# Computing the own value slice beside the key slice, from units of its own, in a cross-attention decoder layer

**Profile.** The page is one execution under the profiler, slowest core; times in us unless marked ns, Lnnn a source line. Parts: engine busy times, 40 slices in busy tenths (PEclk is TensorE's granted clock), DMA queues, the critical chain, the costliest instruction groups (busy, mean ns, idle before and its releaser), DMA issues.

```text
span 866.8 us, 9391 instructions; the slowest of 8 cores (849.0 to 866.8 us)
## 1 busy us (share of the span) xinstructions
PE 790.9 (91%) x3606; PEld 503.4 (58%) x3606; DVE 662.3 (76%) x743; ACT 563.2 (65%) x698; POOL 5.7 (1%) x14
## 2 busy tenths in 40 slices
PE   3869999999977789999997999999999999999994
PEld 2536656675536678878564566666665444554442
DVE  6648989988776766584877788899878777787775
ACT  5465767857766555573775677777877666666662
POOL 0000000000000000000000000000000000000000
PEclk9979999999999978886887999999999999999997
DMA  8999999999999643599999999999999999999971
GB/s 262 331 327 335 334 338 335 335 336 330 333 332 307 199 166 136 170 316 341 315 341 319 318 333 337 340 323 337 341 336 332 338 340 334 336 333 327 335 275 30
DMA packets 38732, 264.00 MB, mean 305 GB/s; under 512 B 6353, under 2 KB 6993, under 8 KB 7200
## 3 DMA queue, kind: packets, MB, share of 16 engines
q1 hardware_dynamic: 38256, 262.57, 91.0%
q0 software_dynamic: 432, 0.84, 0.4%
HBM read 262.18 MB, written 1.22 MB: 304 GB/s over the span
## 4 chain that ended last, share of the span: by engine, by line
PE 50%; DMA 32%; DVE 10%; ACT 5%; issue 2%; SPq 0%; DVEq 0%; ACTq 0%
PE main L1007 40%; DMA raw<-weights 20%; DMA more_raw<-weights 8%; DVE low L675 5%; DMA raw<-own 5%; ACT high L635 3%; PE scores L1124 2%; PE side L1143 2%; PE main L933 1%; PE scores L1112 1%; DVE folded_sum L697 1%; DVE mem_mixed L811 1%; PE side L1037 1%; PE scores L1102 1%; PE scores L933 1%
## 5 line engine op out<-in xcount | busy, mean ns | idle before, releaser
L675 DVE TENSOR_TENSOR low<-raw,high 128x1024 fp32r<-128x1024 f32 x388 | 452.6, 1220 | 104.4 <-ACT high L635 103.9
L635 ACT ACTIVATE high<-raw 128x1024 fp32r<-128x1024 f32 x388 | 384.6, 1053 | 111.1 <-DMA raw<-weights 85.5
L1007 PE MATMUL main<-high,tokens 128*68 128x512 f32 x896 | 250.7, 403 | 5.8 <-issue 4.7
L1007 PEld LDWEIGHTS main<-high,tokens 128*68 128x68 f32 x896 | 125.4, 142 | 89.0 <-issue 6.5
L1007 PE MATMUL main<-high,hidden 128*68 128x512 f32 x512 | 140.2, 395 | 7.0 <-ACT high L635 6.6
L675 DVE TENSOR_TENSOR more_low<-more_raw,high 128x1024 fp32r<-128x1024 f32 x96 | 112.3, 1220 | 17.8 <-ACT high L635 17.7
L635 ACT ACTIVATE high<-more_raw 128x1024 fp32r<-128x1024 f32 x96 | 95.7, 1053 | 34.4 <-DMA more_raw<-weights 24.4
L1007 PE MATMUL main<-low,tokens 128*68 128x512 f32 x344 | 110.0, 401 | 1.3 <-DVE low L675 0.6
L1007 PEld LDWEIGHTS main<-high,hidden 128*68 128x68 f32 x512 | 68.2, 138 | 60.7 <-ACT high L635 10.8
L1007 PEld LDWEIGHTS main<-low,tokens 128*68 128x68 f32 x344 | 47.7, 141 | 37.1 <-DVE low L675 6.8
L527 ACT ACTIVATE main_out<-main 68x512 f32<-68x512 f32 (+1 forms) x52 | 28.2, 591 | 43.9 <-PE main L1007 43.1
(11 more groups left out here) (136 smaller groups left out, 622.6 us busy)
## 6 DMA issues: line engine op xcount, KB each, us to landing
raw<-weights SPq DMA_DIRECT2D x134, 1024.0 KB, 20.5
raw<-own SPq DMA_DIRECT2D x60, 1024.0 KB, 19.1
more_raw<-weights SPq DMA_DIRECT2D x42, 1024.0 KB, 27.2
more_raw<-own SPq DMA_DIRECT2D x6, 1024.0 KB, 16.2
mem_rows<-mem SPq DMA_DIRECT2D x1, 2048.0 KB, 33.9
cached_keys<-cache_k SPq DMA_DIRECT2D x1, 2048.0 KB, 24.0
cached_values<-cache_v SPq DMA_DIRECT2D x1, 2048.0 KB, 10.7
pool_map<-w_pool SPq DMA_DIRECT2D x1, 1024.0 KB, 27.1
```

Of the source, the lines that this page charges most:

```text
L635: act.activation(high_of(n)[:, cols], raw(n)[:, cols], ACT.Copy).then_inc(high_ready, 1)
L675: return dve.tensor_tensor(ins_out, whole, high.bitcast(F32), ALU.subtract)
L1007: ins = pe.matmul(main_bank(b, c)[0:rows, :], tokens, w[:, kk, 512 * c:512 * c + 512], start=start and x == 0, stop=stop and x == len(pass ...
```

**Old kernel.**

| what | value |
|---|---|
| device time, median of 3 runs | 881.63 us (858.98, 881.63, 905.18) |
| profiled execution, own time | 868.67 us |
| its span, slowest core (core 2) | 866.8 us (cores 849.0 to 866.8) |
| granted TensorE clock, mean of core 2 | 0.936 |
| PE / PE load / DVE / ACT busy | 91% / 58% / 76% / 65% |
| HBM read | 262.18 MB, 304 GB/s over the span |
| chain that ended last, by engine | PE 50%, DMA 32%, DVE 10%, ACT 5%, issue 2% |
| slice products L933, scores L1124, mixing L1143 in 160 to 480 us, busy | 55.9, 32.5, 19.9 us |

**Reference program.**

```python
def _rms(x, g):
    y = x * lax.rsqrt(jnp.mean(x * x, axis=-1, keepdims=True) + EPS)
    return y * g
...
def _mem_kv(mem, g_mem, w_k, w_v):
    m = _rms(mem, g_mem)
    k = (m @ w_k).reshape(Bn, N_MEM, N_XHEADS, XHEAD_DIM)
    v = (m @ w_v).reshape(Bn, N_MEM, N_XHEADS, XHEAD_DIM)
    return k, v

def _cross_attn(h, k, v, w_q, w_o):
    q = (h @ w_q).reshape(Bn, L, N_XHEADS, XHEAD_DIM)
    s = jnp.einsum('blhd,bmhd->bhlm', q, k) / math.sqrt(XHEAD_DIM)
    p = jax.nn.softmax(s, axis=-1)
    o = jnp.einsum('bhlm,bmhd->blhd', p, v).reshape(Bn, L, D_MODEL)
    return o @ w_o

def _layer(x, mem_k, mem_v, ...):
    ...                                   # causal pooling and gated convolution of h @ w_in
    x = x + jnp.concatenate([ya, yb], axis=-1) @ w_out
    x = x + _cross_attn(_rms(x, norm_attn), mem_k, mem_v, w_q, w_o)
    hm = _rms(x, norm_mlp) @ w_up
    x = x + jnp.square(jax.nn.relu(hm)) @ w_down
```

**Patch.** The value slice gets two units of its own ahead of the key slice: the weights' 256 columns of this core, each unit loaded in two pieces. The slice is turned (turn_v) and mixed with the probabilities for its 256 columns of head 0, so v 0 has only the other 256 columns (2 units instead of 4, blocks 256 wide). The key slice is split into high and low and scored directly against the queries of its 256 columns, so the two blocks of stage k for head 0 have one unit each instead of two. There are 240 units. The norm ahead of q comes behind the value slice instead of behind the key slice. The load of the cached values waits for the last prompt scores instead of for the end of v 0, and stands three units earlier in the queue. The cached values are the moving operand of the sample output (512 columns, one head for each 32 rows), which is then copied and turned; the sample scores go through the heads in the inner loop. Lags of several small pieces are changed.

```diff
-STAGES = (("mix", 4, 8), ("out", 2, 8), ("k_slice", 1, 2), ("q", 2, 8), ("k", 8, 2), ("v", 4, 4), ("o", 2, 8),
+STAGES = (("mix", 4, 8), ("out", 2, 8), ("v_slice", 1, 2), ("k_slice", 1, 2), ("q", 2, 8), ("k", 8, 2), ("v", 4, 4), ("o", 2, 8),
           ("up", 8, 8), ("down", 2, 32))
-SLICES = ("k_slice",)
-
-OWN_STAGES = ("k_slice", "q", "k", "v", "o")
+SLICES = ("v_slice", "k_slice")
+
+SLICED = 2
+
+OWN_STAGES = ("v_slice", "k_slice", "q", "k", "v", "o")
...
+            count = whole - 1 if stage == "k" and key_block(b)[0] == 0 else whole // 2 if (stage, b) == ("v", 0) else whole
...
+def own_rows(b):
+
+    stage, j = b
+    n = LAST[b] - FIRST[b] + 1
+    if stage == "v_slice" or b == ("v", 0):
+        return [(OWN_AT["v"] + 2 * i, OWN_AT["v"] + 2 * i + 1) for i in range(n)]
+    if stage == "k":
+        return [(OWN_AT["k"] + 2 * j + 2 - n + i,) for i in range(n)]
+    return [(OWN_AT[stage] + {"q": 8, "v": 4, "o": 8}.get(stage, 0) * j + i,) for i in range(n)]
+
+
+OWN_ROWS = {FIRST[b] + i: rows for b in FIRST if b[0] in OWN_STAGES for i, rows in enumerate(own_rows(b))}
...
 LAG = {
-    "mem": 0, "w_pool": 1, "cache_k": 4, "cache_v": 11, "extra_0": 0, "extra_1": 8, "fold": 2,
+    "split_slice": 3, "turn_v": 2,
+    "mem": 0, "w_pool": 1, "cache_k": 4, "cache_v": 8, "extra_0": 0, "extra_1": 8, "fold": 2,
     "pool_diff": 1, "pool_map": 3, "conv": 0, "gate": 1, "turn_mem": 3, "sample_scores": 2,
     "fold_k": 1, "split_k": 1, "scores": 3, "softmax": 0, "probs": 1,
-    "turn_probs_0": 3, "turn_probs_1": 6, "mem_mix": 1, "fold_v": 1, "sample_out": 1}
-ACT_LAG = {"conv": 4, "fold_out": 1, "sample_out": 4}
+    "turn_probs_0": 4, "turn_probs_1": 4, "mem_mix": 1, "fold_v": 1, "sample_out": 1, "sample_turn": 2}
+ACT_LAG = {"conv": 4, "fold_out": 1}
...
-after(LAST["k_slice", 0], "norm", ATTN)
+after(LAST["v_slice", 0], "norm", ATTN)
+after(LAST["v_slice", 0], "slice_out", 1)
 after(LAST["k_slice", 0], "slice_out", 0)
 after(LAST["o", 1], "norm", MLP)
 after(LAST["down", 1], "norm", FINAL)
-after(LAST["v", 0], "slice_out", 1)
+after(FIRST["q", 0] + LAG["turn_v"], "turn_v")
+after(FIRST["q", 0] + LAG["split_slice"], "split_slice")
...
-                        sp.wait_ge(units_used, LAST["v", 0] + 1)
+                        sp.wait_ge(scored, 4)
...
-                    source = own[OWN_SPLITS.index(n)] if n in OWN_SPLITS else weights[SHARED_SPLITS.index(n)]
-                    sp.dma_start(raw(n), source).then_inc(raw_loaded[slot], 16)
+                    if n in SHARED_SPLITS:
+                        sp.dma_start(raw(n), weights[SHARED_SPLITS.index(n)]).then_inc(raw_loaded[slot], 16)
+                    elif len(OWN_ROWS[n]) == 1:
+                        sp.dma_start(raw(n), own[OWN_ROWS[n][0]]).then_inc(raw_loaded[slot], 16)
+                    else:
+
+                        to = raw(n).rearrange("p (e k n) -> p e k n", e=2, n=SLICE)
+                        cols = slice(0, SLICE) if n <= LAST["v_slice", 0] else slice(SLICE, 2 * SLICE)
+                        for e, row in enumerate(OWN_ROWS[n]):
+                            sp.dma_start(to[:, e, :, :], own[row].rearrange("p (k n) -> p k n", n=HD)[:, :, cols]).then_inc(raw_loaded[slot], 16)
...
+                    elif what == "turn_v":
+                        wait_filled(act, what)
+                        act.activation(VALUES[:, :, :], side(what).rearrange("p (m n) -> p m n", m=MT), ACT.Copy).then_inc(values_kept, 1)
+                    elif what == "split_slice":
+                        act.wait_ge(kv_copied, 2)
+                        act.activation(SLICE_HIGH[:, :, :], KV[0][:, :, :], ACT.Copy).then_inc(slice_high, 1)
...
-                        act.activation(XS[:, :, 0, OWN:T], SAMPLE_OUT, ACT.Copy).then_inc(sample_high, 1)
+                        act.activation(MAIN_OUT[:, 1, :], SAMPLE_OUT, ACT.Copy).then_inc(sample_copied, 1)
+                    elif what == "sample_turn":
+                        act.wait_ge(sample_turned, 1)
+                        act.activation(sample_tokens(0), SAMPLE_TURNED, ACT.Copy).then_inc(sample_high, 1)
...
+                            if b == 0:
+
+                                dve.tensor_copy(FOLDED_SUM[:, 0:SLICED, :], turned(F[:, 0, :], PK, P)[:, 0:SLICED, 0:OWN])
+                                rows = turned(F[:, 0, :], PK, P)[:, SLICED:PK, :].rearrange("p j (a t) -> p j t a", a=2)
+                                dve.tensor_reduce(FOLDED_SUM[:, SLICED:PK, :], rows, AX.X, ALU.add).then_inc(o_summed, 1)
+                            else:
+                                add_rows(0, piece(0)).then_inc(o_summed, 1)
...
+                        if stage == "v_slice":
+                            pe.wait_ge(copied, copies_through(("out", 0)))
+                    if stage == "k_slice":
+                        high, low = (w.rearrange("p (k n) -> p k n", n=P) for w in (high_of(n), low_of(n)))
+                        for k in range(KT):
+                            if k % (KT // HALVES) == 0:
+                                pe.wait_ge(low_ready, HALVES * n + k // (KT // HALVES) + 1)
+                            ins = slice_products(0, i, [high[:, k, :], low[:, k, :]], k, MEMTH[:, k, :], MEMTL[:, k, :])
+                    else:
+                        high, low = (w.rearrange("p (k n) -> p k n", n=SLICE) for w in (high_of(n), low_of(n)))
+                        for kk in range(CH):
+                            k = CH * i + kk
+                            if kk % (CH // HALVES) == 0:
+                                pe.wait_ge(low_ready, HALVES * n + kk // (CH // HALVES) + 1)
+                            for a in range(2):
+                                ins = slice_products(1, a, [w[:, kk, P * a:P * a + P] for w in (high, low)], k, MEMTH[:, k, :], MEMTL[:, k, :])
+                            if i and kk == CH // 2 - 1:
+
+                                sum_squares(ATTN, T)
                     ins.then_inc(units_used, 1)
...
-                        if b == ("v", 0):
-                            pe.wait_ge(pm_split, 4)
-                        elif b == ("o", 0):
-
-                            pe.wait_ge(kv_copied, 2)
-                    if stage == "v":
-                        wide, tiles = 1, 4
-                    else:
-                        wide, tiles = 2, 2
+                        if b == ("q", 0):
+
+                            pe.wait_ge(kv_copied, 1)
+                    wide, tiles, cols = geometry(b)
                     total = {"k": HT, "down": FT}.get(stage, KT)
                     high, low = (w.rearrange("p (k n) -> p k n", k=tiles) for w in (high_of(n), low_of(n)))
+                    skip = SLICED if stage == "k" and key_block(j)[0] == 0 else 0
                     for kk in range(tiles):
-                        k = tiles * i + kk
-                        start, stop = k == 0, k == total - 1
+                        k = tiles * i + kk + skip
+                        start, stop = k == skip, k == total - 1
 
                         if k % PK == 0 and j == 0:
                             if stage in ("mix", "q", "up"):
@@ -984,10 +1068,10 @@
                                 pe.wait_ge(sample_split, 1)
                             elif stage == "down":
                                 pe.wait_ge(hid_split, k // PK + 1)
-                        if stage == "k" and k == 0:
+                        if stage == "k" and k == skip:
                             pe.wait_ge(q_split, key_block(j)[0] + 1)
-                        if stage == "v" and j == 2 and k % PK == 0:
-                            pe.wait_ge(pm_split, 4 + k // PK + 1)
+                        if stage == "v" and j % 2 == 0 and k % PK == 0:
...
-                                ins = pe.matmul(main_bank(b, c)[0:rows, :], tokens, w[:, kk, 512 * c:512 * c + 512],
+                                ins = pe.matmul(main_bank(b, c)[0:rows, 0:cols], tokens, w[:, kk, cols * c:cols * c + cols],
                                                 start=start and x == 0, stop=stop and x == len(passes) - 1)
-                    if b == ("v", 0):
-
-                        for a in range(2):
-                            if i == 0 and a == 1:
-
-                                pe.wait_ge(copied, copies_through(("k", 2 * HEADS - 1)))
-                            for kk in range(tiles):
-                                k = tiles * i + kk
-                                ins = slice_products(1, a, [w[:, kk, P * a:P * a + P] for w in (high, low)], k, MEMTH[:, k, :], MEMTL[:, k, :])
                     ins.then_inc(units_used, 1)
 
                 def fold(b):
@@ -1024,8 +1099,16 @@
                         pe.wait_ge(copied, copies_through(b))
                         for c in range(COPIES[b]):
                             empty("fold", b, c)
-                            for x in range(PK):
-                                ins = pe.transpose(turned(F[:, c, :], PK, P)[:, x, :], MAIN_OUT[:, c, P * x:P * x + P], ident)
```

(93 more changed lines are left out.)

35 lines of the change are left out of this document (24 added, 11 removed).

**Estimate beforehand.** Weight queue bounds the kernel until 256 us and after 360 us, with PE, ACT and DVE setting the pace from 280 to 360; -10 - 2 + 3 = -9 us takes 868.7 to 859 us. Within 2% 0.62, faster 0.3, slower 0.08.

**Outcome.** Change in run time: -1.2%.

| what | before | after |
|---|---|---|
| device time, median | 876.54 us (858.98 to 905.18, 4 runs) | 850.68 us (849.01 to 852.17, 4 runs) |
| ratio, the longest executions left out | 1 | 0.9882 (95% interval 0.9835 to 0.9928) |
| profiled execution, span of the slowest core | 866.8 us | 847.2 us |
| spans of the cores | 849.0 to 866.8 us | 833.6 to 847.2 us |
| granted clock of the cores | 0.932 to 0.971 | 0.965 to 0.972 |

The kernel is 1.2% faster, about 10 us. The medians lie further apart because the kernel before had executions that were slowed by a lower clock; the ratio leaves the longest of them out.

The account below looks back on a forecast made before the run.

Parts of the forecast that it names:

- The rule that the end is the moment at which the queue goes on plus the bytes still to come: After 360 us the weight queue is full again, so its refill moment plus the bytes still to come sets the end.
- The value slice's units ahead of q: Two value-slice units added where the queue is full: the end of q moves by 2 x 3.1 = 6.3 us.
- Key 7 moves 2 us earlier: End of the last key block: +6.3 us (slice), -5 (two k units), -3 (sample scores), 2 us earlier.
- the k term: In the k blocks, two units fewer, DVE cuts included, bring key 7 forward by 5 us.
- From key 7 to the end of the pause: From key 7 to the queue's refill: 26 us become 16, as it refills after the last scores, 10 us earlier.
- The bare chain through ScalarE and VectorE: From a k block to its scores, hidden by slice products before: 11 us where it lay bare, plus 4.6 us of scores.
- Sample scores worth 3 us: Ahead of the refill, sample scores that took 5.7 us take an estimated 3 us less with heads side by side.
- the sample output: Behind the refill, 11.6 us become an estimated 8 us less, off the path since the queue is full by then.
- The cached values cost 3 us: At the queue's refill, the cached values stand ahead of one more unit: +3 us.
- The strongest rival: Rival C of the follow-ups, over 360 to 480 us: the gain is mainly clock, 12 to 18 us; no chance given.

**Why the prediction was right, and which of its steps were not.**

The forecast was 859 us from a profiled 868.7 us, a ratio of 0.989; the measured ratio is 0.9882. The sum came out right, of its terms only some did, and that their errors cancel was luck. The absolute 859 us was 8 us too high for the measured 850.68 us, mostly because six cores of the profiled execution had a low clock: they ended at 859.4 to 866.8 us, the two others at 849.0 and 853.8 us.

**The main cause.** The kernel before computed the value slice inside block v 0, between the last key block (key 7) and the moment at which the weight queue, which stands before the load of the cached values, could go on. In the changed kernel those 96 products run ahead of q, and the queue goes on earlier. At equal clock (the mean span of the cores at a granted clock of 0.958 or above, over all executions of a kernel) the change took off 9.8 us on the second chip, 843.9 to 834.1 us. With the 96 products put back into the changed kernel it was 1.3 us faster than the kernel before on a third chip (844.3 to 843.0 us), and its queue went on at 343.2 us instead of 336.8 us (medians over the cores, two chips). With 192 put back it went on at 356.0 us and the kernel took 20.2 us more than the changed kernel on the same chip. With 72 of the 96 left out of the kernel before, that one became 4.2 us faster at equal clock. So the products are most of the gain: 5.6 us by what was left out (4.2 us x 96/72), an estimate, and 8.5 us by what was put back (9.8 less 1.3). The small rest has no run of its own.

**The three terms of the sum, by the traces.** The kernel before is read on the two cores of its profile that kept their clock (0.97), the changed kernel as the mean of eight cores on the same chip. Two cores are few, so a microsecond or two is open.

| step | forecast | before | changed | moved |
|---|---|---|---|---|
| end of key 7 | -2 us | 328.0 us | 323.8 us | -4.2 us |
| from there to the moment at which the queue goes on | -10 us | 23.0 us | 15.5 us | -7.5 us |
| from there to the end | +3 us | 500.4 us | 501.6 us | +1.2 us |
| all | -9 us | 851.4 us | 840.9 us | -10.5 us |

**The rule that the end is the moment at which the queue goes on plus the bytes still to come: right.** With the products put back, 192 of them, the queue went on 19.2 us later, the time grew by 20.2 us, and what lay between that moment and the end was the same (497.2 against 496.7 us). From the other side, loading the cached values three units later let three units out in the pause and took 7.9 us off (840.17 to 832.29 us) without moving the end of the pause.

**The value slice's units ahead of q add 6.3 us: right in kind, too small.** VectorE took the last sample queries of q 8.2 us later on the first chip (medians), and 9.5 us later on the second (251.1 and 260.6 us). The split loads have rows of 1 KB, and in their stretch, 160 to 180 us, the queue moved 316 GB/s at a DMA share of 1.00, where the kernel before with fewer products had 338 GB/s on the same chip (medians). That is 20 x 22/338 = 1.3 us of the 3.2; that the rows are the reason is argued and not shown.

**Key 7 moves 2 us earlier, as 5 us come back in the k blocks and 3 us from the sample scores: the k term was too small.** From the last sample queries to the end of key 7 the kernel before took 73.2 us on the second chip (251.1 to 324.2 us; read from the run that leaves out 72 products, all of them behind key 7), the changed kernel 60.4 us (260.6 to 321.0 us): 12.8 us less instead of 8. With both sample products as before it was 61.8 us on the third chip. So about 1.4 us belong to the sample scores and some 11 us to the k blocks with their scores, where 5 us were forecast. Which part is the two units fewer, the direct scores of the key slice or the changed lags was not taken apart.

**From key 7 to the end of the pause, 26 us become 16: right in kind.** 26 us was read at a low clock; at the high one 23.0 us became 15.5 us. The chain of core 5 of the kernel before, which kept its clock, from the last matmuls of key 7 to the last scores (start us, us, what):

```profile
324.88 1.87 PE main L1007 x8
326.75 0.57 issue
327.33 2.10 PE main L1007 x8
329.43 2.74 PE main L933 x24
...
339.46 2.74 PE main L933 x24
342.20 2.83 PE scores L1124 x24
```

The bare chain through ScalarE and VectorE, put at 11 us from earlier key blocks, took 11.2 us on the slowest core of the changed kernel (324.8 to 336.0 us). With 96 products back, 4.4 of their 10.9 us were hidden behind it.

**Sample scores worth 3 us: not more than 2 us seen.** The 16 matmuls took 4.5 us at the high clock with the old order and 1.9 to 2.0 us with the new one; the 5.7 us that the forecast went by were at a lower clock. With both sample products as before, the ratio was 0.9889 instead of 0.9873, the queue went on 1.7 us later on another chip, and at equal clock 2.1 us were lost. That the sample output (11.6 to 1.9 us), behind the pause, would give nothing was right: its old form did not show in the time.

**The cached values cost 3 us: the step that failed.** The prediction counted one unit more behind the pause and expected a longer rest; there is one more unit, 151 instead of 150. The rest was 1.2 us longer at equal clock on the first chip, and 2.5 us shorter than that of the kernel before with fewer products on the second (499.2 to 496.7 us). The 507.4 us of the kernel before (median of all cores) against 501.3 us is mostly its clock: the two cores that kept theirs had 499.3 and 501.5 us. By the order of the loads, four units may follow the cached values at once in the changed kernel and two in the kernel before, whose queue then waits for v 1; whether this pays for the unit more is not shown. But the same place has a price that the prediction did not see: the queue, in order, stops for 24 us (316.4 to 340.5 us) in front of a load that waits for the scores, while slots are free behind it. Moved back by three units it gave 7.9 us, nearly as much as the whole change.

**The strongest rival, a clock that only looks like a gain: a part of the ratio, not of the 9.8 us.** In the profile of the kernel before, six cores ran at a granted clock of 0.79 to 0.86 from 280 to 480 us and ended at 859.4 to 866.8 us; the two others ran at 0.93 and ended at 849.0 and 853.8 us. Two of these cores (us, busy, clock, DMA share, GB/s), first core 3 and then core 5:

```profile
280.00:480.00 200.00, 183.84 (x888) 143.63 (x887) 140.54 (x184) 115.76 (x168) 0.55 (x1) 0.79 0.77 257
```

```profile
280.00:480.00 200.00, 180.15 (x943) 136.72 (x942) 148.46 (x192) 124.88 (x179) 0.55 (x1) 0.93 0.82 275
```

Core 3 refilled its queue at 356.4 us, core 5 at 349.7 us. So the 19.6 us between the two profiled spans hold both the change and this clock. The ratio of many executions doesn't take them wholly apart either: on the third chip, low cores (0.90 to 0.94, ending near 854 us) set the time of 9 of 13 executions of the kernel before, while in none of 22 executions of the changed kernel, as it is or with products back, on three chips, did a core fall that low (with the cached values moved back, or with the old sample products, it was one of four each). That is why 0.9928 with the 96 products back looks like half of the gain. Only cores of equal clock tell the two apart. The Trainium skill, page "TensorE: Matmul & The Clock Gate", section "Seeing it yourself", tells of a limiter that takes a whole die to 13/16 of the clock once three of its cores run dense matmuls. The 0.81 of four of the low cores in the 20 us windows from 320 to 360 us fits its figure, but not the whole die: the two other cores of each die stood at 1.00 in the same windows. And the changed kernel with 192 products more never fell to it on another chip (0.95 to 0.97 on all cores). What put the six cores there, and why the changed kernel met it less often, stays open.

**What to carry to other kernels.**

Where one in-order queue feeds everything, look for its pauses and not for busy engines: ask what the next load waits for, what of the work ahead of that moment could stand elsewhere, and what free slots lie idle behind it. Work moved into a stretch in which the queue is full cost a little more than its bytes here (8.2 to 9.5 us for 6.3 us of queue time); work taken out ahead of the end of a pause pays nearly one for one (192 products put back, 22.2 us of them, cost 20.2 us), less the part that another engine's chain hid. And before two spans or two ratios are compared, compare the clocks and the spans of all cores.

**What the runs showed of the hardware.**

**Small products overlap when neighbours write different groups of 32 partitions.** The sample scores are the same 16 matmuls (32 records of 379 ns) in both kernels; before, all four of one head stood in a row, and they took 4.50 us on a core with a high clock:

```profile
255.12 4.50 PE scores L1102 x32
```

With the head as the inner loop the 32 records take 2.0 us, 2.25 times less. It is the order alone: put back into the changed kernel, the old order took 4.50 us again on six of eight cores. The Trainium skill, page "TensorE: Matmul & The Clock Gate", section "Measured speedup vs the span model", has 2.38 times for three tiles of 32 columns with moving operands of 512 columns; with four groups of 4 rows and 256 columns this trace shows the same kind of gain.

**A long run of tiny matmuls lowers the clock though PE counts as busy.** In the kernel before with fewer products, core 3 ran the sample output, 32 matmuls of 4 columns (64 records), from 374.1 us on for 10.7 us, and the windows over it show:

```profile
370.00:380.00 10.00, 10.00 (x63) 9.28 (x62) 7.50 (x8) 7.27 (x10) 0.00 (x0) 0.85 1.00 338
380.00:390.00 10.00, 10.00 (x36) 8.84 (x37) 4.88 (x6) 2.99 (x5) 0.00 (x0) 0.50 0.99 366
390.00:400.00 10.00, 9.31 (x42) 6.17 (x41) 6.55 (x7) 5.84 (x8) 0.00 (x0) 0.97 0.86 308
```

PE is busy for all of 380 to 390 us at a granted clock of 0.50, the level of 1.2 GHz, and the matmuls of 512 columns behind the small ones start at that level (0.63 us each in the trace, and 0.39 us ahead of them). In the changed kernel, with 8 matmuls of 512 columns, the same core and chip show 0.83 there:

```profile
380.00:390.00 10.00, 8.03 (x30) 4.61 (x29) 8.99 (x11) 7.63 (x11) 0.00 (x0) 0.83 1.01 347
```

The small matmuls put back into the changed kernel show the same on a third chip: 0.50 on core 1 from 370 to 380 us, with PE busy throughout. There the DMA share stayed at 0.97 and above from 360 to 400 us on all cores, and no cost of the clock could be measured. In the kernel before with fewer products the share fell to 0.86 in the last row above, so there it may have cost a microsecond.
